# Three groups of work moved in a two-layer decoder trunk: the next layer's first modulation products, the first expert's hidden rows, and a modulation fold

### Which function is being tuned?

```python
c_act = jax.nn.silu(c)
for l in range(DEPTH):                                  # DEPTH = 2
    mod = (c_act @ w_mod[l] + b_mod[l])[:, None, :]     # 1024 -> 6 x 1024
    sh1, sc1, g1, sh2, sc2, g2 = jnp.split(mod, 6, axis=-1)
    h = rms_norm(x, norm_mix[l]) * (1 + sc1) + sh1
    proj = h @ w_in[l]
    ...                                                 # three mixers
    x = x + g1 * (mix @ w_out[l])
    h2 = rms_norm(x, norm_ffn[l]) * (1 + sc2) + sh2
    x = x + g2 * moe_ffn(h2, w_router, router_bias, moe_w_gate[l], moe_w_up[l], moe_w_down[l])
return rms_norm(x, norm_final)

# moe_ffn, for each expert e (EXPERT_FF = 256)
he = jax.nn.silu(ht @ w_gate[e]) * (ht @ w_up[e])
y = y + combine[:, e:e + 1] * (he @ w_down[e])
```

### What was edited?

In layer 0 the first piece of the next layer's modulation (`next_rows(0)`) is multiplied after the four masked `mb` products of the state mixer and no longer before three transposes (`turned(2)` to `turned(4)`); its fold and the copy behind it (`next_fold(0)`, `next_T(0)`) go behind the `mk` products. In both layers the fold of modulation piece 6 goes between the two query projections `q0` and `q1`, on TensorE and VectorE. In both layers step 1 of the expert loop splits the hidden rows of expert 0 before the gate and up weights of expert 2 and no longer among them, on ScalarE and VectorE. The plan of the banks follows.

```diff
@@ bank_plan
-    p += [("mod4", "v"), ("mod5", "v"), ("q0", "v"), ("q1", "v"), ("mod6", "v"), ("mod7", "v")]
+    p += [("mod4", "v"), ("mod5", "v"), ("q0", "v"), ("mod6", "v"), ("q1", "v"), ("mod7", "v")]
...
-    p += rows_of(0) + [("qk2", "a"), ("qk3", "a"), ("qk4", "a")] + fold_of(0)
-    p += [(f"mb{b}{t}", "v") for t in range(2) for b in range(2)] + [("cpT", "v")]
-    p += [(f"mk{b}{t}", "v") for t in range(2) for b in range(2)] + [("co0", "v"), ("co1", "v")]
+    p += [("qk2", "a"), ("qk3", "a"), ("qk4", "a")]
+    p += [(f"mb{b}{t}", "v") for t in range(2) for b in range(2)] + rows_of(0) + [("cpT", "v")]
+    p += [(f"mk{b}{t}", "v") for t in range(2) for b in range(2)] + fold_of(0) + [("co0", "v"), ("co1", "v")]
@@ TensorE
-                tok("q0", 0, 0, 384, 0), tok("q1", 0, 0, 384, 1)
-                mod(6), mod(7)
+                tok("q0", 0, 0, 384, 0)
+                mod(6)
+                tok("q1", 0, 0, 384, 1)
+                mod(7)
@@ TensorE
                 mod(10), mod(11)
-                next_rows(0)
                 pe.wait_ge(s_rot, (l + 1) * 8)
                 turned(2), turned(3), turned(4)
-                next_fold(0)
                 chunk_products("mb", 4)
+                next_rows(0)
                 pe.wait_ge(s_cp, l + 1)
                 transposes(l, "cpT", [((t * 2 + h) * P, cPb[:, t, h, :]) for t in range(TB) for h in range(2)])
                 chunk_products("mk", 1)
+                next_fold(0)
@@ ScalarE
                 scaled_rows("a"), scaled_rows("b"), scaled_rows("k")
+                turned(2), turned(3), turned(4)
                 next_sums(0)
-                turned(2), turned(3), turned(4)
@@ ScalarE
                 for n in range(E):
+                    if n == 1:
+                        both(hidden_high, 0, s_hTs)
                     if 0 < n < E - 1:
                         gate_up_high(n + 1, 0, 0)
                         gate_up_high(n + 1, 0, 1)
...
                         gate_up_high(n + 1, 1, 0)
-                    if n:
+                    if n > 1:
                         both(hidden_high, n - 1, s_hTs)
@@ VectorE
-                rope_q(0), rope_q(1)
-                mod_out(6), mod_out(7)
+                rope_q(0), mod_out(6)
+                rope_q(1), mod_out(7)
@@ VectorE
-                next_T(0)
                 masked_products("mb", Mst, Arb)
...
                 masked_products("mk", aak, Ark)
+                next_T(0)
@@ VectorE
                 for n in range(E):
+                    if n == 1:
+                        both(hidden_low, 0, (s_hTl,))
                     if 0 < n < E - 1:
                         gate_up_low(n + 1, 0)
...
-                    if n:
+                    if n > 1:
                         both(hidden_low, n - 1, (s_hTl,))
                     if n < E - 1:
                         gate_up_low(n + 1, 1)
```

### What does the profiler show before the change?

One profiled execution on the slowest core, in us unless ns is written; L12 is line 12 of the kernel. 1 busy time (PEld: TensorE's weight loads), 2 busy tenths in 40 slices (PEclk: granted clock), 3 DMA queues, 4 the chain that ended last, 5 costly groups with the idle time before them and its releaser, 6 DMA issues. The chain is left out here.

```text
span 878.1 us, 15932 instructions
## 1 busy us (share of the span) xinstructions
PE 815.7 (93%) x5981; PEld 607.8 (69%) x5981; DVE 655.4 (75%) x1297; ACT 380.1 (43%) x682; POOL 62.1 (7%) x73
## 2 busy tenths in 40 slices
PE   3898999899999899999998999999999999999995
PEld 0586765579864577777777867568985476787774
DVE  2256887566555889999977769685557589999977
ACT  2201201144334577787822021115533376878762
POOL 0000230130000000000000014123000000000000
PEclk9999999799999999999999999999999999999998
DMA  8999975931023479999888949380000519999961
GB/s 311 376 310 334 320 258 191 307 109 69 3 98 107 180 244 359 358 357 362 288 284 251 329 167 336 117 292 3 4 2 1 191 46 321 363 351 350 361 248 49
DMA packets 135434, 197.77 MB, mean 225 GB/s; under 512 B 14272, under 2 KB 87730, under 8 KB 135346
## 3 DMA queue, kind: packets, MB, share of 16 engines
q1 hardware_dynamic: 134194, 195.50, 64.7%
q10 hardware_dynamic: 1152, 1.05, 0.5%
HBM read 194.44 MB, written 1.05 MB: 223 GB/s over the span
## 5 line engine op out<-in xcount | busy, mean ns | idle before, releaser
L2202 DVE TENSOR_TENSOR gate_up_low<-weight_ring,gate_up_high 128x1024 fp32r<-128x1024 f32 x128 | 150.4, 1218 | 8.2 <-ACT gate_up_high L1540 6.1
L1540 ACT ACTIVATE gate_up_high<-weight_ring 128x1024 fp32r<-128x1024 f32 x128 | 131.4, 1057 | 55.3 <-DMA weight_ring<-in_moe_w_up_dram 45.5
L1230 PE MATMUL bank<-gate_up_high,slot_T_high 128*128 128x512 f32 x256 | 104.2, 407 | 0.4 <-DVE slot_T_low L2319 0.3
L1231 PE MATMUL bank<-gate_up_low,slot_T_high 128*128 128x512 f32 x256 | 101.5, 396 | 0.0
L1232 PE MATMUL bank<-gate_up_high,slot_T_low 128*128 128x512 f32 x256 | 101.3, 396 | 0.0
L817 PE MATMUL bank<-activations_T,weight_ring 128*128 128x256 f32 x416 | 94.1, 389 | 4.0 <-ACT activations_T L1427 2.4
L836 PE MATMUL bank<-weight_ring,activations_T 128*128 128x384 f32 (+2 forms) x256 | 94.9, 527 | 2.3 <-DMA weight_ring<-in_w_in_dram 2.3
L817 PEld LDWEIGHTS bank<-activations_T,weight_ring 128*128 128x128 f32 x416 | 81.1, 196 | 15.8 <-issue 4.3
L836 PEld LDWEIGHTS bank<-weight_ring,activations_T 128*128 128x128 f32 x256 | 48.6, 193 | 42.7 <-issue 19.0
L2202 DVE TENSOR_TENSOR down_low<-weight_ring,down_high 128x1024 fp32r<-128x1024 f32 x64 | 75.5, 1222 | 0.3 <-DVEq L489 0.3
L1546 ACT ACTIVATE down_high<-weight_ring 128x1024 fp32r<-128x1024 f32 x64 | 67.7, 1058 | 14.7 <-DMA weight_ring<-in_moe_w_down_dram 14.7
(11 more groups left out here) (356 smaller groups left out, 1339.0 us busy)
## 6 DMA issues: line engine op xcount, KB each, us to landing
modulation_ring<-in_w_mod_dram SPq DMA_DIRECT2D x44, 1024.0 KB, 6.6
weight_ring<-in_moe_w_gate_dram SPq DMA_DIRECT2D x64, 512.0 KB, 4.8
weight_ring<-in_moe_w_up_dram SPq DMA_DIRECT2D x64, 512.0 KB, 6.0
weight_ring<-in_moe_w_down_dram SPq DMA_DIRECT2D x32, 1024.0 KB, 6.1
weight_ring<-in_w_in_dram SPq DMA_DIRECT2D x9, 2048.0 KB, 11.4
weight_ring<-in_w_out_dram SPq DMA_DIRECT2D x4, 2048.0 KB, 11.2
weight_ring<-in_w_mod_dram SPq DMA_DIRECT2D x4, 1024.0 KB, 12.1
weight_ring<-in_w_in_dram SPq DMA_DIRECT2D x2, 1608.0 KB, 9.8
```

The source lines that it names most:

```text
L1230: mm(out_, a_hi, b_hi, start=start, stop=False)
L1231: mm(out_, a_hi, b_lo, start=False, stop=False)
L1540: A(parts(gu_hi[j], 4 * c)[part], parts(ring[:, j], 4 * c)[part], ACT.Copy).then_inc(s_guhi[c], 1)
L2202: tt(lo, w, hi.bitcast(F32), ALU.subtract).then_inc(lo_sem, 1)
```

### How fast was the old version?

| | before |
|---|---|
| median of 3 executions | 874.72 us (874.01 to 878.08) |
| the profiled execution's own time | 879.89 us |
| its span | 878.1 us |
| PE (TensorE matmul) busy | 815.7 us (93%) |
| DVE (VectorE) busy | 655.4 us (75%) |
| ACT (ScalarE) busy | 380.1 us (43%) |
| DMA moved | 197.77 MB, mean 225 GB/s |
| granted TensorE clock, mean | 0.978 |

### What was predicted before the run?

TensorE, busy for 815.7 of 878.1 us, was taken to bound the kernel, so only its waits could be saved. 3.0 + 1.2 + 0.1 = 4.3 us off 874.7 us gave 870.4, said as 870.6 us, range 867.6 to 873.6 us.

### Faster or slower?

The edit saved 0.63% of the run time.

| | before | after |
|---|---|---|
| median, 20 executions each | 877.12 us (872.09 to 879.80) | 870.93 us (868.57 to 876.10) |
| ratio after / before | | 0.9937, 95% interval 0.9923 to 0.9952 |
| span of the profiled execution | 878.1 us | 870.4 us |
| its mean granted TensorE clock | 0.978 | 0.985 |
| PE busy | 815.7 us | 810.3 us |

The kernel is 0.63% faster by the ratio: 5.5 us of 877.1 us, with 4.2 to 6.8 us inside the interval.

A forecast was written before the change was run, and what follows sets the result against it.

The forecast's parts named there:

- The 3.0 us for the modulation products: Layer 0: TensorE's waits of 0.60 and 2.43 us for the next layer's modulation weights go, taken as 3.0 us saved.
- The 1.2 us for the expert loop: Expert loop, step 1: the 1.82 us wait for expert 0's rows goes, but later waits limit the gain to 0.6 us a layer.
- The 0.1 us for the fold between the queries: Query projections: the fold fills a gap of VectorE, not of TensorE, so it saves 0.1 us at most.
- A little of it will be lost in waits behind: Whole kernel: later waits take back a little of the 4.3 us saved, so 870.4 us becomes 870.6 us.
- 2.84 us for the masked products: Layer 0: time given for the masked products, now ahead of the modulation products, while the weights arrive.
- the weights should have landed before TensorE comes: Layer 0: with three transposes and the masked products ahead, modulation weights, there by 164.0 us, land before TensorE needs them.

### Why the forecast of the time held, and what it missed

The kernel went from 877.12 to 870.93 us in medians of 20, ratio 0.9937 (0.9923 to 0.9952), which is 5.5 us (4.2 to 6.8). The forecast was 4.3 us of waits removed, 870.6 us after rounding for losses, in a range of 867.6 to 873.6 us, with slightly more chance on "within 0.5%" than on faster. The time lay in the range; the kernel was faster by more than 0.5%. That the figure was met within 0.3 us is luck: the forecast started from 874.7 us, the median of three runs, which 20 runs put at 877.1 us, and it took off 4.1 us where 5.5 us came off. The two errors cancel. From 877.1 us the same saving would have given 873.0 us, still in the range.

**The main cause** is that TensorE, on which the kernel's time hangs, stands idle for less time in two places, and the larger of the two, by the traces, is its wait for the modulation weights in layer 0. Before, the next layer's first modulation products waited 0.60 and 2.43 us for their DMA, while transposes and masked products that don't need these weights stood behind them. At full clock the stretch from the gate rows' products to the first state step takes 12.7 us with the wait and 9.8 to 10.1 us without, so 2.6 to 2.9 us went there. The other place is the expert loop, 1.3 us in both layers. The timed kernels agree but can't rank the two: the modulation products moved alone saved 2.3 us (0.4 to 4.2; ratio 0.9974), the expert loop changed alone 2.1 us (0.2 to 4.0; ratio 0.9976), and both without the fold 4.5 us (2.7 to 6.3; ratio 0.9949). With the move of the modulation products undone and the rest as changed the kernel saved 2.4 us; with the 2.3 us of the move alone that makes 4.7 us of the 5.5 us.

**The 3.0 us for the modulation products.** The mechanism was right: the weights were there when TensorE came, and the products ran in one piece. Its size was 2.6 to 2.9 us by the traces. The forecast, which had the transposes as ready, hadn't seen the new wait of 0.81 us: the transposes, now earlier, meet GpSimd's rotated keys before they are ready. At full clock the old order also had a wait of 0.55 us for VectorE behind the products, which went.

**The 1.2 us for the expert loop.** Right, and for the reason given. The first wait (1.82 us in layer 0) went, VectorE did the same work in the same time, and a wait of 1.05 us stood before the down products one expert later. In eight traces, four with the old and four with the new loop, the new one was 0.7 us shorter in layer 1 and 0.6 us in layer 0, 1.3 us together. The part alone was timed at 2.1 us (ratio 0.9976, 0.9954 to 0.9998), too wide to say more. In layer 0 TensorE also met a wait of 0.89 us at the turning of expert 0's rows. In the profiled execution of the kernel before it wasn't there, as the clock was at 0.50 from 307 to 309 us, and TensorE came later; with the old loop at full clock (three unread products added in the wait for the weights) it was 0.89 us too.

**The 0.1 us for the fold between the queries.** It is nearer to nothing. From the first query product to the end of the gate rows' products TensorE took 73.7 and 73.8 us with it and 73.6 to 73.9 us without, in traces at full clock there.

**"A little of it will be lost in waits behind."** This step doesn't show: the time saved is no smaller than the waits. The two sizes above make 3.9 to 4.2 us, at or just under the lower end of what was measured (4.2 to 6.8 us), and no loss has to be put against them. The other thing that moved is the granted clock, of which the forecast said nothing. The time lost to it, (1 - mean granted clock) x span, was 15.4 us (14.6 to 16.2) over 35 runs of the kernel before and 11.7 us (10.6 to 12.7) over 20 of the changed one. These runs weren't taken side by side; in runs that were, it was 16.0 us before and 13.0 us with both large parts. A straight line through the 35 runs gives 0.76 us of time for each microsecond so lost, one through the 20 gives 0.51; through the 12 runs of each other kernel they give 0.3 to 1.1, so this price is a rough one. By the first two, as an estimate, 3.7 us less lost time would be worth 1.9 to 2.8 us. Added to the waits that makes 5.8 to 7.0 us, where 5.5 us (4.2 to 6.8) were measured. The Trainium skill, "TensorE: Matmul & The Clock Gate", Terms, puts the penalty of a slow stretch at its length times (1 - K/N), which would be the full 3.7 us; the lines through these 35 and 20 runs show less.

**A price was read at the wrong clock.** The forecast gave 2.84 us for the masked products. The kernel before ran 48 instructions of them at a clock of 0.50 in 2.84 us and 48 more of the same shape, a few lines on, at 1.00 in 1.54 us. The sum didn't use the number, but the step "the weights should have landed before TensorE comes" did. At full clock the transposes and masked products fill 2.8 us and not 5.2 us. In the changed kernel the second half of the weights came at 160.07 us, some 0.5 us before their products began, and 0.81 us of the time ahead of them was the new wait for GpSimd; without that wait TensorE would have stood some 0.3 us for the weights, by estimate. The price should also have told that the stretch ran slowly, 163 to 173 us at half clock, and that the wait removed had something beside it.

**What stays open** is why the clock is higher. From the trace of the kernel before, the removed wait seemed to be the cause: the clock fell in it, at 163.0 us. Two things speak against the simple form of that. With the modulation products moved alone the gain was 2.3 us (0.4 to 4.2), not the 5 to 6.5 us that wait and slow stretch together would give. And with the wait kept and the other parts changed, the profiled execution stood idle for 2.38 us and ran at full clock behind it. Filling the wait with three products that nobody reads decides nothing: the lost time stayed at 15.3 us and the kernel gained nothing (ratio 1.0015, 0.9987 to 1.0043), but in its trace TensorE stood idle for 1.91 us a little later, and the clock fell there, at 168.8 us. Of the five traces with the modulation products in the old order three have a slow stretch between 160 and 176 us, each in or behind an idle stretch of 1.9 to 2.4 us, and of the three with the new order none has, nor an idle stretch of more than 0.9 us from 150 to 170 us. This fits a new order that keeps the clock up in this stretch, but eight traces don't show it, and idle time isn't the whole of it: the kernel before also had slow stretches near 98 and 521 us, where TensorE had been busy without a gap for 5 us. The drop in lost time with the products moved alone (15.4 to 13.9 us) is at the edge of its interval.

### What carries over to other kernels?

When an engine that is busy for 93% of the time waits for a DMA, look for work behind it whose operands are there, put that ahead, and count the wait's length less the wait that the moved work meets. Here that is 3.0 - 0.8 = 2.2 us, and 2.6 to 2.9 us went, as a wait of 0.55 us further on went too. A wait inside a loop whose feeding engine is full comes back one step later, so count only the slack that the next step shows: 1.3 us of 3.3 us here. Read the granted clock of the stretch before taking a price from its rows, and don't build on where one trace has its slow stretches, as many of them come and go between executions: only their mean over many runs says what they cost. Start a forecast from enough runs: three put the kernel before 2.4 us under the median of 20, more than half of what was forecast.

### What did the runs show of the hardware?

- One kernel's executions differ in time mostly by the granted clock. Over 35 runs of the kernel before, time and mean clock correlate at -0.80, with times from 871.4 to 881.0 us.
- Slow stretches stand at 0.50; the longest inside a kernel took 10 us (163 to 173 us in the kernel before), the others less. In the eight traces of nearly the same program each has one between 36 and 47 us and one between 278 and 310 us; the others, as those near 98, 161 to 176, 248, 521 and 644 us, are there in some executions only.
- With a wait of 3.0 us filled by products that nobody reads, down to 0.24 us of idle time, the clock still fell in that execution, to 0.54 to 0.60 on average from 168 to 176 us, after an idle stretch of 1.91 us further on. An idle stretch of 2.38 us in another kernel's execution was followed by a clock of 1.00.
- An fp32 product of 128x512 stands in the timeline as two instructions: three such products are the line with x6, 2.74 us, and six the line with x12, 5.31 us.
